# Gathers, dots and the first quad's loads placed elsewhere in a streaming-encoder block on one core

## The chip, the cores and the metric

The kernel runs on one core of one Trainium2 chip. The metric is the time of one execution in device microseconds (us); lower is better.

## What is computed

One residual block over 512 frames of width 1024, in float32: a norm, a combined projection, a pooling mixer and forgetting attention, an output projection, and then the part that matters here, a retrieval feed-forward layer (PEER), with 8 heads that each pick 16 of 16384 experts:

```
q = (ht @ w_query).reshape(T, 8, 2, 128)
s1, s2 = q[:, :, 0] . sub_keys[0], q[:, :, 1] . sub_keys[1]
v1, i1 = top_k(s1, 16);  v2, i2 = top_k(s2, 16)
top_s, top_pos = top_k(v1 + v2 over all 256 pairs, 16)
gates = softmax(top_s)
a = gelu(u_e . x)            for the 128 experts e that a frame picked
y = sum over e of gate_e * a_e * v_e
```

## The kernel before

Every float32 product on TensorE is made of three matmuls, of a high part (`wh`, `hh`, `Wh`) and a low part (`wl`, `hl`, `Wl`) of each operand. SyncE (SP) loads a weight chunk of 128x1024 into one of three `raw` buffers, ScalarE (ACT) copies it to `wh`, and POOL subtracts to get `wl` (line 508); in the last twelve chunks of `uT` VectorE (DVE) makes every second `wl` (line 1521). `wh` and `wl` have four buffers each. Chunk n of `raw` may be loaded only when `wl` of chunk n-3 is made, and `wh` of chunk n may be written only when TensorE is done with chunk n-4.

The 384 frames of tokens 128 to 511 are served densely: TensorE multiplies them with all 16384 rows of `uT`, in 128 steps of 128 experts. This text calls such a step an **up frame**; c counts them from 0 at `UP_W` (four early ones lie ahead), and c runs to 123. ScalarE takes the result through a gelu (line 715) and stores it in `a_dram`. Frames c = 64 to 111 are the **gate frames**: beside its 24 matmuls each has two groups of eight small matmuls (line 1066) that turn picked slots and gates into a dense matrix of gates, one group (even) after two of the frame's eight steps and one (odd) after six. VectorE makes the one-hot tiles `oh` of a group (lines 1485 and 1500; two buffers, so group g waits until TensorE is done with g-2), ScalarE scales the odd group's tile (line 750) and copies the results out (line 757). After the 128 up frames come 32 **quads**: TensorE multiplies gate times activation with `v`. The first quad needs `gt` and `wf`, loaded by `load_quad(0)`, a product on VectorE (`sent_product`, line 1530, and `kept_product`, 1540), and its high and low parts.

The other 128 tokens (and 32 of the 384) are served sparsely. POOL gathers the picked rows by indirect DMA (line 521) into a ring of `ROWS` = 8 buffers called `picked`, and VectorE makes 160 **dots** of them with the token's row in `wide` (line 1364): dots 0 to 31 with the 32 tokens' rows, then TensorE changes the rows in `wide` (line 982, the **change of rows**, after `UPS_FEW` frames of the second batch), then dots 32 to 159. Gather j may be issued only when dot j-8 is done, since it writes the same buffer.

What sets the order is written out by hand. On POOL each `wl` is followed by the gathers that `rows_after(n)` lists for that frame, and the next `wl` stands behind them. On VectorE `dots_to(n)` says how many dots are done by then: 38 within the retrieval (`DOTS_OF`), 5 and 6 more up to the gate frames, so 49; then `49 + (g+1) * GATE_DOTS // 96` after group g of the 96. Within a gate frame ScalarE's order is: scale the odd group, two copies out, gelu, and `hi_to`, the copy `wh` of the chunk four ahead, which waits for its load:

```python
if j >= DOTS + ROWS:
    pool.wait_ge(first_added, j - DOTS - ROWS + 1)
elif j >= ROWS:
    pool.wait_ge(dots_done, j - ROWS + 1)
```

```python
act.wait_ge(*landed(n))
if n >= SPLIT:
    act.wait_ge(w_used, n - SPLIT + 1)
```

Of the kernel before, what the change touches and what calls it, by code (L numbers as in the profile page):

```python
# [45 lines left out]
ROWS = 8  # L46
PICKS = PH * TOPK
FEW = 32
AT = DT - FEW
DOTS = FEW + PICKS  # L50
# [7 lines left out]
QUAD = 4  # L58
QUADS = NCH // QUAD
LOADS = 3  # L60
# [9 lines left out]
UP_REST = UP_GATE + UPS_GATE  # L70
CHUNK_GROUPS = GROUPS // UPS_GATE
TAIL_W = UP_W + UP_REST - UP_EARLY
UPS_FEW = 49
MOVE_UP, FEW_GELU = 8, 52
ROWS_W = 11
DOTS_RETR = FEW + 6
DOTS_WAIT, DOTS_SOFT = 5, 11
DOTS_GATE = DOTS_RETR + DOTS_SOFT
GATE_DOTS = 84
SPLITS_ON_POOL = True  # L80
PIECES = 8

# [10 lines left out]
def program(nc, xvT, wst, consts, w_pool, keysT, uT, u, v, out):  # L93
# [6 lines left out]
    with ctx:  # L100
# [87 lines left out]
        retr = ExitStack()  # L188
# [176 lines left out]
        def low_done(n):  # L365

            return v_lo if by_dve(n) else w_lo, sum(by_dve(m) == by_dve(n) for m in range(n + 1))

        def raw_of(n):

            s = (n - V_W) % VRAW
            return raw[:, n % RAW, :] if n < V_W else raw[:, (V_W + s) % RAW, :] if s < RAW else xraw[:, s - RAW, :]

        def landed(n):

            c = n - V_W
            return (raw_in[n % RAW], 16 * (n // RAW + 1)) if n < V_W else (v_in[c % VRAW], 16 * (c // VRAW + 1))

        def rows_after(n):

            c, gate, rest = n - UP_W, UP_GATE - UP_EARLY, UP_REST - UP_EARLY
            first = gate - ROWS_W
            tail = DOTS - first - GATE_DOTS
            retr = [j for j in range(first) if c == ROWS_W + j]
            gates = [first + i for i in range(GATE_DOTS) if c == gate + i * UPS_GATE // GATE_DOTS]
            last = [first + GATE_DOTS + i for i in range(tail) if c == rest + i * (NCH - UP_REST - 1) // tail]
            downs = [DOTS + i for i in range(PICKS) if n == (V_W + i - 2 if i >= ROWS else V_W - 2 + i // 2)]
            return retr + gates + last + downs
# [5 lines left out]
        def few_gates(q):  # L394

            return gbuf[:, KEPT - 1, QUAD * q:QUAD * q + QUAD, HALF - FEW:HALF]
# [4 lines left out]
        @block.sync  # L401
        def _(sp):
            def load_x(i):
                sp.dma_start(x[:, 2 * i:2 * i + 2, :], xT[:, 2 * i:2 * i + 2, :]).then_inc(in_x[i], 16)

            def load_first():
                sp.dma_start(raw[:, 0, 0:T], wst[0][:, 0:T]).then_inc(in_half, 16)
                sp.dma_start(xv[:, 0:N_VEC + T], xvT[:, 0:N_VEC + T]).then_inc(in_row, 16)
                sp.dma_start(raw[:, 0, T:], wst[0][:, T:]).then_inc(raw_in[0], 16)
                sp.dma_start(x[:, 1, :], xT[:, 1, :]).then_inc(in_x[0], 16)  # L410
                load_x(1)

            def load_quad(q):
                s, chunks = q % LOADS, slice(QUAD * q, QUAD * q + QUAD)
                if q == 0:
                    sp.wait_ge(oh_used, GROUPS)
                    for half in range(2):
                        sp.wait_ge(gp_stored[half], 16 * PIECES * (SENT // 2))
                elif q < LOADS:
                    sp.wait_ge(w_used, V_W)  # L420
                else:
                    sp.wait_ge(W_lo, 2 * (q - LOADS + 1))
                sp.dma_start(gt[s][:, :, :], g_dram[:, :, chunks, :].rearrange("h p c t -> p h (c t)"))\
                  .then_inc(gt_in[s], 16)
                for j in range(2):
                    sp.wait_ge(a_out[j], 16 * (q + 1))
                sp.dma_start(wf[s][:, :, :].rearrange("p (g c) t -> p g (c t)", g=2),
                             a_dram[2 * q:2 * q + 2].rearrange("g p c t -> p g (c t)")).then_inc(at_in[s], 16)

            def weights(n):  # L430
                if n < EARLY_W:
                    return wst[n]
                if n < QUERY_W:
                    return uT[n - EARLY_W]
                if n < UP_W:
                    return wst[EARLY_W + n - QUERY_W]
                return uT[UP_EARLY + n - UP_W] if n < V_W else v[n - V_W]

            load_first()
            for n in range(1, END_W):  # L440
                if n == 4:
                    sp.dma_start(wp[:, :, :], w_pool).then_inc(in_pool, 16)
                    sp.dma_start(keys[:, :, :], keysT).then_inc(in_keys, 16)
                c = n - V_W
                for q in range(QUADS):
                    if c == (1, 3, 5)[q] if q < LOADS else c == QUAD * q - 6:
                        load_quad(q)
                if RAW <= c < VRAW:
                    sp.wait_ge(x_free, 1)
                elif c >= VRAW:  # L450
                    sp.wait_ge(*low_done(n - VRAW))
                elif n >= RAW:
                    sp.wait_ge(*low_done(n - RAW))
                sp.dma_start(raw_of(n), weights(n)).then_inc(landed(n)[0], 16)
                if n in (1, 2):
                    load_x(n + 1)
                if n == 2:
                    sp.dma_start(cst[:, :], consts).then_inc(in_consts, 16)

            sp.wait_ge(dve_copied, 1)  # L460
            sp.dma_start(out[0], y[:, 0:D]).then_inc(stored, 16)
            for b in range(DB - 1):
                sp.wait_ge(dve_copied, b + 2)
                sp.wait_ge(act_copied, b + 1)
                sp.dma_start(out[1 + b], y[:, (1 + b) * D:(2 + b) * D]).then_inc(stored, 16)
            sp.wait_ge(dve_copied, DB + 1)
            sp.dma_start(out[DB][:, 0:T], y[:, DB * D:DB * D + T]).then_inc(stored, 16)
            sp.wait_ge(act_copied, DB)
            sp.dma_start(out[DB][:, T:D], y[:, DB * D + T:(DB + 1) * D]).then_inc(stored, 16)
            sp.wait_ge(stored, 16 * (TB + 1))  # L470
# [323 lines left out]
        def _(pe):  # L794
# [246 lines left out]

            ups_of(UP_EARLY, UPS_FEW)
            pe.wait_ge(dots_done, FEW)
            rows_to_wide(hh, hl, slice(0, FIRST))
            ups_of(UP_EARLY + UPS_FEW, UPS_RETR + UPS_SOFT - 1 - UPS_FEW)
            pe.wait_ge(sel_ready, 1)
# [75 lines left out]
        def _(dve):  # L1122
# [8 lines left out]
            def step(instruction):  # L1131

                nonlocal count
                count += 1
                instruction.then_inc(dve_done, 1)
# [39 lines left out]
            for what, i in in_turn:  # L1175
# [45 lines left out]
                if what == "norm":  # L1221
                    n, c = i, i // 2
# [94 lines left out]
                elif what == "score":  # L1317
                    c, r = i
# [21 lines left out]
                elif what == "scale":  # L1340
                    c, r = i
                    first, end = BLOCKS[r][0], BLOCKS[r][-1] + 1
# [25 lines left out]
            taken_dots = 0  # L1368

            def dots_to(n):  # L1370

                nonlocal taken_dots
                while taken_dots < n:
                    dot(taken_dots)
                    taken_dots += 1
# [104 lines left out]
            for g in range(GROUPS):  # L1480
# [8 lines left out]
                else:  # L1489
                    step(equal)  # L1490
                dots_to(DOTS_GATE + (g + 1) * GATE_DOTS // GROUPS)
                if g % 2:
# [40 lines left out]
            def kept_product(q):  # L1533

                chunks = slice(QUAD * q, QUAD * q + QUAD)
                for half in range(KEPT):
                    first = (SENT + half) * HALF
                    size = min(HALF, AT - first)
                    of = wf[q % LOADS][:, :, first:first + size]
                    dve.tensor_tensor(of, gbuf[:, half, chunks, 0:size], of, ALU.mult).then_inc(wf_ready, 1)  # L1540

            def weights_lo(q):

                dve.wait_ge(W_hi, 2 * (q + 1))
                dve.tensor_tensor(Wl[q % 2][:, :, AT:DT], few_gates(q), Wh[q % 2][:, :, AT:DT].bitcast(F32), ALU.subtract)\
                   .then_inc(W_lo, 1)
                dve.wait_ge(wf_ready, 3 * (q + 1))
                dve.tensor_tensor(Wl[q % 2][:, :, 0:AT], wf[q % LOADS][:, :, :], Wh[q % 2][:, :, 0:AT].bitcast(F32),  # L1548
                                  ALU.subtract).then_inc(W_lo, 1)

            late_splits = [n for n in range(TAIL_W, V_W) if by_dve(n)]
            left = DOTS - taken_dots
            for i, n in enumerate(late_splits):
                split_lo(n)
                dots_to(DOTS - left + (i + 1) * left // len(late_splits))
            dve.wait_ge(gp_used, FREE_BANKS + GROUPS)
            sent_product(0)
            kept_product(0)
            weights_lo(0)
            sent_product(1)  # L1560
            kept_product(1)
            for q in range(1, QUADS + 1):
                first = QUAD * (q - 1)
# [79 lines left out]
```

## Time and profile before

| what | us |
|---|---|
| median of 3 runs | 1438.64 (1436.23 to 1438.94) |
| the profiled execution | 1434.09 |
| its span in the trace | 1431.9 |
| TensorE (PE) busy | 1402.8 (98%) |
| VectorE (DVE) busy | 1113.4 (78%) |
| POOL busy | 973.5 (68%) |
| ScalarE (ACT) busy | 630.7 (44%) |

The trace is of the profiled execution alone. The rest of its time, 2.19 us, lies outside the span. A busy share is a mean over stages, and the stages differ: the up frames up to c = 63 end near 572 us, the gate frames near 843 us, the up frames near 890 us, and the quads fill the rest.

### The profile page before, as it was taken

What the parts mean: (1) busy time and instruction counts of PE and PEld (TensorE: products, weight loads), DVE (VectorE), ACT (ScalarE), POOL (GpSimd) and SP (SyncE); (2) the same over time, 40 slices, a digit from 0 to 9 for tenths busy, and PEclk for the clock granted to TensorE, in tenths of its full rate; (3) what the DMA queues carried; (4) which work ended last, traced back from release to release, by engine and by line L of the source; (5) the groups of instructions that cost most, each with busy time, mean ns of one, the idle gap of its engine ahead of it and who ended that gap; (6) DMA issues with size and microseconds to landing.
All of it is one profiled execution on the core that took longest, in us unless ns stands there. A gap on an engine that the chain in (4) does not pass through costs nothing.

```text
span 1431.9 us, 20825 instructions
## 1 busy us (share of the span) xinstructions
PE 1402.8 (98%) x7567; PEld 1246.0 (87%) x7567; DVE 1113.4 (78%) x1974; ACT 630.7 (44%) x1027; POOL 973.5 (68%) x559
## 2 busy tenths in 40 slices
PE   9999999999999979999999999799999999999998
PEld 7766788899999979999999999688888888888887
DVE  6688551699999994989888896777777776777775
ACT  6775453333433324666666652333333333333332
POOL 3421544346988859777677777588878888888883
PEclk9999999999999989999999999899999999999999
DMA  6321333236988959899999999988888888888883
GB/s 229 104 88 46 103 109 103 89 99 216 336 305 295 304 183 331 312 340 378 390 374 387 339 315 417 397 336 339 340 341 340 309 335 341 341 339 314 332 299 118
DMA packets 127098, 394.23 MB, mean 275 GB/s; under 512 B 12472, under 2 KB 28984, under 8 KB 127040
## 3 DMA queue, kind: packets, MB, share of 16 engines
q1 hardware_dynamic: 70384, 200.60, 39.2%
q0 software_dynamic: 41472, 151.01, 28.0%
q10 hardware_dynamic: 15184, 41.98, 7.5%
q8 instruction: 20, 0.33, 0.1%
q14 instruction: 38, 0.31, 0.1%
HBM read 351.57 MB, written 41.96 MB: 275 GB/s over the span
## 4 chain that ended last, share of the span: by engine, by line
PE 69%; DVE 22%; POOL 2%; DMA 2%; ACT 2%; issue 2%; DVEq 0%; ACTq 0%
PE bank L797 20%; PE bank L798 19%; PE bank L799 19%; PE bank L1066 6%; DVE picked L1364 4%; DVE hit L1431 1%; DVE hit L1436 1%; DVE ku L1391 1%; DVE ku L1398 1%; POOL wl L508 1%; DVE sc L1392 1%; POOL picked L521 1%; DMA raw<-v_dram 1%; DVE pos L1415 1%; DVE pos L1422 1%
## 5 line engine op out<-in xcount | busy, mean ns | idle before, releaser
L508 POOL TENSOR_TENSOR wl<-raw,wh 128x1024 fp32r<-128x1024 f32 x202 | 485.9, 2406 | 174.0 <-ACT wh L541 171.0
L797 PE MATMUL bank<-hh,wh 128*128 128x352 f32 (+1 forms) x1184 | 407.5, 344 | 9.6 <-POOL wl L508 7.8
L799 PE MATMUL bank<-hh,wl 128*128 128x352 f32 (+1 forms) x1184 | 396.4, 335 | 0.0
L798 PE MATMUL bank<-hl,wh 128*128 128x352 f32 (+1 forms) x1184 | 396.2, 335 | 0.0
L541 ACT ACTIVATE wh<-raw 128x1024 fp32r<-128x1024 f32 (+1 forms) x217 | 228.1, 1051 | 233.6 <-PE bank L799 139.7
L797 PE MATMUL bank<-wh,Wh 128*128 128x512 f32 x768 | 299.5, 390 | 2.4 <-DVE Wl L1548 2.4
L799 PE MATMUL bank<-wh,Wl 128*128 128x512 f32 x768 | 299.3, 390 | 0.0
L798 PE MATMUL bank<-wl,Wh 128*128 128x512 f32 x768 | 299.3, 390 | 0.0
L797 PEld LDWEIGHTS bank<-hh,wh 128*128 128x128 f32 x1184 | 224.5, 190 | 18.1 <-issue 8.9
L798 PEld LDWEIGHTS bank<-hl,wh 128*128 128x128 f32 x1184 | 225.0, 190 | 7.1 <-issue 0.2
L799 PEld LDWEIGHTS bank<-hh,wl 128*128 128x128 f32 x1184 | 223.6, 189 | 7.6
L521 POOL DMA_INDIRECT picked<-v_dram,picks x128 | 192.8, 1506 | 25.5 <-issue 20.2
L1364 DVE SCALAR_TENSOR_TENSOR picked<-picked,wide 128x1024 f32<-128x1024 f32 x160 | 194.0, 1213 | 13.1 <-DMA picked<-u_dram,picks 8.6
L521 POOL DMA_INDIRECT picked<-u_dram,picks x128 | 124.0, 969 | 106.6 <-DVE picked L1364 92.8
L797 PEld LDWEIGHTS bank<-wh,Wh 128*128 128x128 f32 x768 | 144.5, 188 | 33.0 <-issue 2.8
L798 PEld LDWEIGHTS bank<-wl,Wh 128*128 128x128 f32 x768 | 144.5, 188 | 30.0
L799 PEld LDWEIGHTS bank<-wh,Wl 128*128 128x128 f32 x768 | 144.4, 188 | 30.0
L1515 DVE SCALAR_TENSOR_TENSOR wide<-picked,pick_a,wide 128x1024 f32<-128x1024 f32 x128 | 163.7, 1279 | 0.6
L508 POOL TENSOR_TENSOR wl<-xraw,wh 128x1024 fp32r<-128x1024 f32 x54 | 129.8, 2403 | 49.3 <-ACT wh L541 48.6
L541 ACT ACTIVATE wh<-xraw 128x1024 fp32r<-128x1024 f32 x72 | 76.4, 1061 | 195.0 <-PE bank L799 180.7
L1485 DVE TENSOR_TENSOR oh<-bank,slotT 128x1024 f32<-128x1024 f32 x96 | 117.3, 1221 | 32.9 <-PE bank L1066 27.6
L715 ACT ACTIVATE act_a<-bank 128x352 f32<-128x352 f32 x124 | 57.3, 462 | 135.3 <-PE bank L799 129.8
(217 smaller groups left out, 1683.4 us busy)
## 6 DMA issues: line engine op xcount, KB each, us to landing
raw<-uT_dram SPq DMA_DIRECT2D x128, 512.0 KB, 5.9
xraw<-v_dram SPq DMA_DIRECT2D x72, 512.0 KB, 8.8
raw<-v_dram SPq DMA_DIRECT2D x56, 512.0 KB, 8.8
a_dram<-act_a ACTq DMA_DIRECT2D x64, 352.0 KB, 5.7
wf<-a_dram SPq DMA_DIRECT2D x32, 704.0 KB, 6.6
raw<-wst_dram SPq DMA_DIRECT2D x40, 512.0 KB, 3.3
gates_dram<-gbuf ACTq DMA_DIRECT2D x32, 512.0 KB, 7.7
gt<-gates_dram SPq DMA_DIRECT2D x32, 512.0 KB, 3.9
```

What stands on the lines that cost most here:

```text
L508: pool.tensor_tensor(wl[:, n % SPLIT, :], raw_of(n), wh[:, n % SPLIT, :].bitcast(F32), ALU.subtract).then_inc(w_lo, 1)
L521: pool.indirect_dma_start(out=picked[:, j % ROWS, :], out_offset=None, in_=u if j < DOTS else v_rows, in_offset=bass.IndirectOffsetOnAxis( ...
L541: act.activation(wh[:, n % SPLIT, part], raw_of(n)[:, part], ACT.Copy).then_inc(w_hi, 1)
L715: act.activation(a_of(j), bank[n % 2][:, 0:AT], ACT.Gelu).then_inc(out_done, 1)
L797: pe.matmul(dst, ah, bh, start=start, stop=False)
L798: pe.matmul(dst, ah, bl, start=False, stop=False)
L799: return pe.matmul(dst, al, bh, start=False, stop=stop)
L1066: last = pe.matmul(bank[GP + of % 2][:, t * P:(t + 1) * P], oh[:, of % 2, 1, t, :], oh[:, of % 2, 0, t, :], start=True, stop=True)
L1364: dve.scalar_tensor_tensor(picked[:, j % ROWS, :], picked[:, j % ROWS, :], 1.0, wide[:, :], ALU.mult, ALU.mult, accum_out=few_a[:, 0, j:j ...
L1391: step(dve.max_index(ku[:, n, 0:8], kv[:, n, 0:8], sc[:, 8 * hg + n, b, :]))
L1485: equal = dve.tensor_tensor(oh[:, s], bank[IOTA_BANK][:, 0:P].unsqueeze(1).unsqueeze(1).broadcast_to(both), slotT[:, 0:2, at].unsqueeze(3) ...
L1515: dve.scalar_tensor_tensor(wide[:, :], picked[:, j % ROWS, :], pick_a[:, i:i + 1], wide[:, :], ALU.mult, ALU.add).then_inc(first_added, 1)
```

## The change

Four edits, each a matter of order. (1) Gathers 40 and up no longer stand one behind each frame from c = 51 on, but two behind each of frames 56 to 63, so 56 are issued ahead of the gate frames where 53 were; the change of rows comes one frame later. (2) 90 gathers and 90 dots stand beside the gate frames where 84 did. (3) The loads of the first quad stand ahead of the load of frame 120 in SP's queue, not behind that of the first chunk of `v`. (4) The product of the first quad stands ahead of the last six dots on VectorE.

```diff
-UPS_FEW = 49
+UPS_FEW = 50
 MOVE_UP, FEW_GELU = 8, 52
-ROWS_W = 11
+ROWS_W, ROWS_AGAIN = 11, 56
 DOTS_RETR = FEW + 6
 DOTS_WAIT, DOTS_SOFT = 5, 11
 DOTS_GATE = DOTS_RETR + DOTS_SOFT
-GATE_DOTS = 84
+GATE_DOTS = 90
+DOTS_LATE = 6
...
             c, gate, rest = n - UP_W, UP_GATE - UP_EARLY, UP_REST - UP_EARLY
-            first = gate - ROWS_W
+            before = FEW + ROWS
+            first = before + 2 * (gate - ROWS_AGAIN)
             tail = DOTS - first - GATE_DOTS
-            retr = [j for j in range(first) if c == ROWS_W + j]
+            retr = [j for j in range(first) if c == (ROWS_W + j if j < before else ROWS_AGAIN + (j - before) // 2)]
             gates = [first + i for i in range(GATE_DOTS) if c == gate + i * UPS_GATE // GATE_DOTS]
...
                 for q in range(QUADS):
-                    if c == (1, 3, 5)[q] if q < LOADS else c == QUAD * q - 6:
+                    if c == (-4, 3, 5)[q] if q < LOADS else c == QUAD * q - 6:
                         load_quad(q)
...
             late_splits = [n for n in range(TAIL_W, V_W) if by_dve(n)]
-            left = DOTS - taken_dots
+            left = DOTS - DOTS_LATE - taken_dots
             for i, n in enumerate(late_splits):
                 split_lo(n)
-                dots_to(DOTS - left + (i + 1) * left // len(late_splits))
+                dots_to(DOTS - DOTS_LATE - left + (i + 1) * left // len(late_splits))
             dve.wait_ge(gp_used, FREE_BANKS + GROUPS)
             sent_product(0)
             kept_product(0)
+            dots_to(DOTS)
             weights_lo(0)
```

From `rows_after` on, line numbers of the changed kernel stand two or three higher.

POOL before, at the end of the plain up frames and the start of the gate frames (the rows with x2 begin at c = 64; each `wl` row is one frame):

```order
129 L508 TENSOR_TENSOR wl<-raw,wh 128x1024
130 L521 DMA picked<-u_dram,picks 128x1024
131 L508 TENSOR_TENSOR wl<-raw,wh 128x1024
132 L521 DMA picked<-u_dram,picks 128x1024
133 L508 TENSOR_TENSOR wl<-raw,wh 128x1024
134 L521 DMA picked<-u_dram,picks 128x1024 x2
135 L508 TENSOR_TENSOR wl<-raw,wh 128x1024
136 L521 DMA picked<-u_dram,picks 128x1024 x2
137 L508 TENSOR_TENSOR wl<-raw,wh 128x1024
138 L521 DMA picked<-u_dram,picks 128x1024 x2
139 L508 TENSOR_TENSOR wl<-raw,wh 128x1024
140 L521 DMA picked<-u_dram,picks 128x1024
```

POOL in the changed kernel, from frame 50 on (row 106 is gather 39; the x6 are frames 51 to 56):

```order
105 L510 TENSOR_TENSOR wl<-raw,wh 128x1024
106 L523 DMA picked<-u_dram,picks 128x1024
107 L510 TENSOR_TENSOR wl<-raw,wh 128x1024 x6
108 L523 DMA picked<-u_dram,picks 128x1024 x2
109 L510 TENSOR_TENSOR wl<-raw,wh 128x1024
110 L523 DMA picked<-u_dram,picks 128x1024 x2
```

Six frames go by without a gather, and then each has two; in the gate frames seven of eight now have two gathers, where three of four had.

SP before, at the end of `uT` and the start of `v`:

```order
17 L454 DMA raw<-uT_dram 128x1024 x124
18 L454 DMA raw<-v_dram 128x1024
19 L423 DMA gt<-gates_dram 128x4x256
20 L427 DMA wf<-a_dram 128x2x704
21 L454 DMA raw<-v_dram 128x1024 x2
```

SP in the changed kernel, the same place:

```order
17 L456 DMA raw<-uT_dram 128x1024 x120
18 L425 DMA gt<-gates_dram 128x4x256
19 L429 DMA wf<-a_dram 128x2x704
20 L456 DMA raw<-uT_dram 128x1024 x4
21 L456 DMA raw<-v_dram 128x1024 x3
```

The quad's two loads are now issued ahead of five weight loads that stood ahead of them.

## Rows read from the trace of the kernel before

**Rows 1.** Busy time by stretch: us, busy per engine (instructions), PEclk, DMA share, GB/s
```profile
400.00:440.00 40.00, 40.00 (x250) 40.00 (x250) 38.85 (x126) 14.59 (x20) 33.76 (x20) 1.00 0.90 310
...
495.00:572.00 77.00, 66.24 (x387) 65.42 (x386) 56.93 (x154) 27.11 (x38) 56.24 (x34) 0.91 0.74 256
572.00:843.00 271.00, 269.28 (x1915) 268.99 (x1914) 241.97 (x317) 176.78 (x384) 194.31 (x134) 1.00 0.96 354
843.00:890.00 47.00, 47.00 (x297) 47.00 (x296) 35.55 (x55) 15.73 (x22) 39.36 (x31) 1.00 1.02 397
890.00:905.00 15.00, 5.62 (x36) 4.87 (x36) 7.63 (x7) 4.28 (x6) 6.60 (x4) 0.73 1.03 416
```

**Rows 2.** Waits of PE, whole span: who for whom, us in total, times, longest
```profile
PE bank L797 <- POOL wl L508: 7.8, 1, 7.8
PE bank L1080 <- ACT act_a L715: 7.0, 1, 7.0
...
PE wide L982 <- DVE picked L1364: 1.6, 1, 1.6
```

**Rows 3.** Timeline of POOL, 517 to 605: start, us, instruction [idle before, releaser]
```profile
517.88 0.96 POOL L521 DMA_INDIRECT picked<-u_dram,picks  x1 [15.33 <-DVE picked L1364]
...
568.70 2.42 POOL L508 TENSOR_TENSOR wl<-raw,wh 128x1024 fp32r<-128x1024 f32 x1
...
573.51 2.36 POOL L508 TENSOR_TENSOR wl<-raw,wh 128x1024 fp32r<-128x1024 f32 x1
...
598.37 0.96 POOL L521 DMA_INDIRECT picked<-u_dram,picks  x1 [1.91 <-DVE picked L1364]
...
602.14 2.40 POOL L508 TENSOR_TENSOR wl<-raw,wh 128x1024 fp32r<-128x1024 f32 x1
```

**Rows 4.** Timeline of DVE, 516 to 597: dots 32 and 35, group 9 and its dot
```profile
516.40 1.20 DVE L1364 SCALAR_TENSOR_TENSOR picked<-picked,wide 128x1024 f32<-128x1024 f32 x1
...
528.78 1.21 DVE L1364 SCALAR_TENSOR_TENSOR picked<-picked,wide 128x1024 f32<-128x1024 f32 x1
...
595.74 1.23 DVE L1485 TENSOR_TENSOR oh<-bank,slotT 128x1024 f32<-128x1024 f32 x1 [0.87 <-PE bank L1066]
596.88 1.21 DVE L1364 SCALAR_TENSOR_TENSOR picked<-picked,wide 128x1024 f32<-128x1024 f32 x1
```

**Rows 5.** Timeline of PE, 567 to 601: transposes, first group, groups 8 and 9
```profile
567.15 0.82 PE L1032 MATMUL bank<-cst,sel 128*128 128x128 f32 x6
...
574.85 1.15 PE L1066 MATMUL bank<-oh 128*128 128x128 f32 x8 [1.72 <-DVE oh L1500]
...
597.46 1.05 PE L1066 MATMUL bank<-oh 128*128 128x128 f32 x8
...
600.28 1.05 PE L1066 MATMUL bank<-oh 128*128 128x128 f32 x8
```

**Rows 6.** Timeline of ACT, 570 to 605: slots saved; a high part, a scaling
```profile
570.49 0.85 ACT L738 ACTIVATE slotT<-bank 128x384 f32<-128x384 f32 x2
...
602.75 1.05 ACT L541 ACTIVATE wh<-raw 128x1024 fp32r<-128x1024 f32 x1
603.70 1.27 ACT L750 ACTIVATE oh<-oh,slotT 128x128 f32<-128x128 f32 x4
```

**Rows 7.** Loads of raw, issue to landing: 520 to 560, then 572 to 843
```profile
DMA to landing us min/median/max: 3.2/5.2/7.0
...
DMA to landing us min/median/max: 3.4/6.3/8.4
```

**Rows 8.** Waits of all engines, 572 to 846
```profile
POOL picked L521 <- DVE picked L1364: 69.7, 49, 2.3
```

**Rows 9.** Timeline of PE, 899 to 905: last transposes, first quad
```profile
899.89 1.97 PE L1080 MATMUL bank<-cst,xv 128*128 128x128 f32 x8 [6.95 <-ACT act_a L715]
904.29 0.79 PE L797 MATMUL bank<-wh,Wh 128*128 128x512 f32 x1 [2.43 <-DVE Wl L1548]
```

**Rows 10.** DMA issues, 872 to 895: name, queue, count, KB, median us to landing
```profile
raw<-v_dram SPq DMA_DIRECT2D x3, 512.0 KB, 14.9
```

## The prediction

> **What bounds the kernel now.** I first read the busy time by stretch. TensorE is busy nearly all the time: 250 matmuls in 40 us of plain up frames [rows 1], so 0.16 us each and 3.84 us for a frame of 24. It loses time in two places only: 10.8 of 77 us between 495 and 572, and 9.4 of 15 us from 890 to 905 [rows 1]. The list of its waits names them: 7.8 us for a `wl` of POOL, 1.6 us for the dots ahead of the change of rows, and 7.0 us for a gelu at the start of `v` [rows 2]; behind that the first quad waited 2.43 us more [rows 9]. In the 271 us of gate frames TensorE loses 1.7 us [rows 1], and its groups of eight come every 2.82 us [rows 5], a frame every 5.63. Everything else fits in that beat. So far the change aims at the two right places.
>
> Then I read what the gate frames live on. POOL waits there 49 times for dots, 69.7 us in all [rows 8]; that costs nothing as long as POOL stays far enough ahead. How far is read from one frame. Gather 64, the first behind `wl` of frame 70, waited for dot 56, which VectorE makes in group 9 [rows 3, 4]; `wl` of frame 71 began at 602.14 and ended at 604.5 [rows 3]. Only then may SP load frame 74. With the median landing of 6.3 us [rows 7] it is there at 610.8. ScalarE wants it right after the gelu of frame 70. It made the high part of frame 72 at 602.75 [rows 6], two frames earlier in its order, so it comes to 74 at 602.75 + 11.26 = 614.0. The slack is 3.2 us. And ScalarE stands in order: behind that copy comes the scaling of the next frame's odd group [rows 6], without which TensorE can't go on.
>
> **The change, part by part.** *Gathers issued ahead of the gate frames, 56 in place of 53, and 90 beside them.* By code, the last gather of gate frame k needs 48 + ceil(1.875 (k+1)) dots done, and VectorE has 49 + floor(1.875 (k+1)) after the last group of that frame: in seven frames of eight it needs the very last dot of its own frame. Before, 45 + ceil(1.75 (k+1)) were needed. For frame 70, that is gather 69, dot 61, group 13, in place of gather 65, dot 57, group 10. Three groups of 2.82 us: POOL comes 8.4 us later, and the slack was 3.2. The load of frame 74 then starts at 612.9 and ScalarE stands still until 618.5 where it was to be free at 614.0.
>
> This closes a ring. Last dot of frame k, 0.28 us until POOL starts, gather 0.96, `wl` 2.40 [rows 3], the load, high part 1.05, scaling 1.27 [rows 6], odd group of frame k+1 on TensorE 1.05 [rows 5], one-hot of the odd group of frame k+2, which waited for it, 1.14 until the dot may start, dot 1.21 [rows 4]. Without the load that is 9.36 us, with three handoffs of 0.05 (as from the end of group 7 to the one-hot [rows 4]) 9.5 us. The ring spans two frames, which now take 11.26 us together; it stays hidden only while the load lands within 1.8 us. Loads take 5.2 us in the median of 520 to 560, 6.3 in the gate frames, at least 3.2 [rows 7]. The stretch will move fewer bytes a second than the 354 GB/s of now, since each frame moves about the same in more time, so I take 5.6, nearer the lighter stretch: 15.1 us for two frames, 7.55 for one, 1.93 more than now. Times 47 frames (the first starts free): **+91 us**. With 4.4 us it is +62, with 6.3 it is +107.
>
> The page "DMA: Bandwidth & Descriptors" of the Trainium skill (Anatomy of one DMA) fits a transfer as 2.0 us plus its bytes over 436 GB/s, which makes 3.2 us of a 512 KB load; the rows show that as their smallest value and far more in the middle. By the page the two frames take 12.7 us and this term is +34.
>
> *TensorE's clock.* The ring makes TensorE stand idle for some 4 us in every 15. After its 6.95 us wait a group of eight took 1.97 us [rows 9] where it takes 1.05 at full clock [rows 5], the lower of its two levels; after the wait of 1.72 us at 574.85 it took 1.15 [rows 5]. One such group lies in the ring per two frames: 0 to 0.92 us, at most +22 in all. Between the two waits seen I take half, **+11 us**. The page "TensorE: Matmul & The Clock Gate" of the Trainium skill (A second HAM failure mode) says that frequent short idles between groups of matmuls keep the clock going down and up; by it the term would be the whole +22.
>
> *The stall at the change of rows.* Gather 40 waited 15.33 us for dot 32 [rows 3, 4], and frame 52's `wl` stood behind it: the 7.8 us. In the changed kernel gathers 40 to 42 find their dots done, but gather 43, behind frame 57, waits for dot 35, begun at 528.78 [rows 4]: it starts at 530.3, `wl` of frame 58 ends at 533.7, some 2 us late for TensorE. From there POOL needs 4.81 us a frame with two gathers [rows 3], more than TensorE's 3.84, so frames 59 to 62 are POOL's: frame 62 starts at 552.9 and ends at 556.8, 10 us before the transposes of now at 567.15 [rows 5]. Part is given back at once: `wl` of frame 63 ends at 557.7, the load of 66 lands at 563.3, and ScalarE must copy it before it saves the slots, so at 564.4 in place of 570.49 [rows 6]. That is 6 us; I take **-5 us** at the first group, between 0 and -10. The frame that `UPS_FEW` adds covers the 1.6 us wait and is in that.
>
> *Six more dots beside the gate frames.* 6 x 1.21 us on VectorE, busy 242 of 271 us there [rows 1], and six more gathers of 0.96: hidden by TensorE's beat, and still by the ring's. At most 7 us if the cover were gone.
>
> *The first quad.* To be had are 7.0 us, 2.4 us and the low clock after them (0.92, and some 0.7 in the first quad): 11 us. Against that, six dots of some 1.3 us now stand ahead of the first low part, and the loads of frames 120 to 123 stand behind 1.2 MB in SP's queue. Loads behind these two took 14.9 us [rows 10]; a frame's load has three frames, 11.5 us, for itself, 1.05 and 2.40, so up to 7 us late. Between -11 and +7 I take **-4 us**, as the queue is emptier by the nine tail gathers that were moved away.
>
> Sum: -5 + 91 + 11 - 4 = +93 on the profiled execution's 1434.09, so 1527.1; the median of the runs lies 4.55 above that execution, so **1532 us**.
>
> **The rivals.** *The ring doesn't bind, 9%.* If VectorE or POOL has 5 us more slack than one frame shows, the change keeps only its two repairs: -5 - 4, so 1430 us, faster. It decides at a shift of POOL of 3.2 us against my 8.4. For it: POOL's waits have been harmless so far [rows 8]. Against it: the counts come from the code, and gather 64 did wait for its dot.
> *Short loads, 6%.* At the 3.2 us that some loads took [rows 7], 12.7 us for two frames: +34 - 5 - 4, 1464 us. It needs an idle queue; but each load starts beside a gather.
> *Long loads and a low clock throughout, 7%.* At 7.0 us, the maximum of 520 to 560, and 0.92 for each low group: 17.4 us, +145 - 9, 1575 us or more.
> *The repairs and a few lost us cancel, 2%*: 1438 us. That gathers don't move at all is excluded by the order of POOL.
>
> **How the numbers follow.** The forecast has 76%. Its own range goes from loads of 4.4 us and no clock loss, with -8 and -8 at the repairs (+46, 1485), to loads of 6.3 us and the low clock with +4 in sum at the repairs (+133, 1572). The rivals left out hold 9, 6, 2 and most of 7, some 20 or a little more. Slower by over 0.2%, about what a measurement of this kernel can tell from no change: 76 + 6 + 7 = 89%; within it 2%; faster 9%.
>
> **What would show it.** Right: TensorE's busy share in the gate frames near 75%, the stretch about 360 us long where it was 271; ScalarE's waits for loads of `uT` there, none now, at 4 to 5 us in at least every second frame; the odd group waiting for the scaling; loads near 5.6 us; the frame of first group near 570. Wrong: gate frames of 5.63 us with POOL's waits for dots longer but nobody behind them. Wrong in size: the ring there, but another landing time or none of the low clock.

## The result and the profile after

| | before | changed |
|---|---|---|
| median of 6 runs, us | 1437.18 | 1506.95 (1504.44 to 1519.49) |
| span of the profiled execution, us | 1431.9 | 1503.1 |

The change makes the kernel slower: 1.0497 times the time of before, 95% interval 1.046 to 1.0534. The prediction said slower, 1532 us within 1485 to 1572.

Four marks on TensorE split the 71.2 us by which the span grew: the first and the last group of eight in the gate frames, the first matmul of the first quad, and the end. The timeline of TensorE in the changed kernel has the first three as:

```profile
573.21 1.15 PE L1068 MATMUL bank<-oh 128*128 128x128 f32 x8 [1.25 <-DVE oh L1502]
...
917.85 1.15 PE L1068 MATMUL bank<-oh 128*128 128x128 f32 x8 [1.30 <-ACT oh L752]
...
975.10 0.52 PE L799 MATMUL bank<-wh,Wh 128*128 128x512 f32 x1 [2.60 <-DVE Wl L1550]
```

| stretch | before | changed | difference |
|---|---|---|---|
| start to first group | 574.85 [rows 5] | 573.21 | -1.6 |
| first to last group | 267.4 (to 842.22) | 344.6 | +77.3 |
| last group to first quad | 62.1 (to 904.29 [rows 9]) | 57.3 | -4.8 |
| first quad to the end | 527.6 | 528.0 | +0.4 |

So all of the loss lies in the gate frames. The busy times by stretch, in the columns of [rows 1]:

```profile
495.00:572.00 77.00, 67.24 (x394) 65.37 (x392) 59.95 (x155) 28.47 (x41) 54.69 (x34) 0.94 0.81 279
572.00:912.00 340.00, 283.91 (x1871) 274.39 (x1872) 244.17 (x321) 175.81 (x375) 195.72 (x135) 0.96 0.82 281
```

TensorE was busy 269 of 271 us there before [rows 1] and is now busy 284 of 340. The traffic is down to 281 GB/s where the same stage moved 354 before: bandwidth is not what it is short of there, it waits. For whom, the list of waits of 572 to 912 says (who for whom, us, times, longest):

```profile
POOL picked L523 <- DVE picked L1366: 142.5, 48, 9.4
DVE oh L1487 <- PE bank L1068: 95.0, 74, 5.8
ACT wh L543 <- DMA raw<-uT_dram: 85.6, 35, 5.7
...
PE bank L1068 <- ACT oh L752: 53.9, 28, 4.8
```

Every engine waits for the next one. POOL for a dot (69.7 us before [rows 8]), VectorE for TensorE, ScalarE for a load of `uT` (not once in the gate frames before), TensorE for ScalarE's scaling (not once before). That is how a ring looks in a list of waits: none of the four rows names the limit alone, each is the wait that one engine has in the round.

One round can be followed in the timelines. POOL, ScalarE, TensorE, VectorE and POOL again:

```profile
601.73 0.94 POOL L523 DMA_INDIRECT picked<-u_dram,picks  x1 [0.85 <-DVE picked L1366]
602.69 2.40 POOL L510 TENSOR_TENSOR wl<-raw,wh 128x1024 fp32r<-128x1024 f32 x1
...
611.05 1.06 ACT L543 ACTIVATE wh<-raw 128x1024 fp32r<-128x1024 f32 x1 [2.93 <-DMA raw<-uT_dram]
612.01 1.26 ACT L752 ACTIVATE oh<-oh,slotT 128x128 f32<-128x128 f32 x4
...
613.40 1.90 PE L1068 MATMUL bank<-oh 128*128 128x128 f32 x8 [2.08 <-ACT oh L752]
...
615.34 1.23 DVE L1487 TENSOR_TENSOR oh<-bank,slotT 128x1024 f32<-128x1024 f32 x1 [2.94 <-PE bank L1068]
616.48 1.21 DVE L1366 SCALAR_TENSOR_TENSOR picked<-picked,wide 128x1024 f32<-128x1024 f32 x1
...
617.97 0.93 POOL L523 DMA_INDIRECT picked<-u_dram,picks  x1 [4.26 <-DVE picked L1366]
```

The gather at 601.73 waited for the last dot of its frame; `wl` of frame 69 ended at 605.09 and freed the buffer for the load of frame 72, which ScalarE had at 611.05 after standing 2.93 us; the scaling and the group of TensorE followed at once, then the one-hot and the dot, and at 617.97 the gather two frames on: 16.2 us for two frames, where TensorE's own work takes 11.3. This group took 1.90 us in place of 1.05: the granted clock was 0.50 in 613.8 to 616.8, the lower level.

Ahead of the gate frames the repair is smaller than its stall was. In POOL's timeline gather 43 is the one that waits now:

```profile
532.35 0.94 POOL L523 DMA_INDIRECT picked<-u_dram,picks  x1 [7.93 <-DVE picked L1366]
533.30 2.35 POOL L510 TENSOR_TENSOR wl<-raw,wh 128x1024 fp32r<-128x1024 f32 x1
```

and TensorE pays 3.86 us for it, where it paid 7.8 [rows 2], and 4.74 us more for ScalarE's slots, which stood behind the load of frame 66:

```profile
535.79 0.66 PE L799 MATMUL bank<-hh,wh 128*128 128x352 f32 x1 [3.86 <-POOL wl L510]
...
568.79 0.55 PE L1034 MATMUL bank<-cst,sel 128*128 128x128 f32 x3 [4.74 <-ACT slotT L740]
```

### The profile page after: what moved, and what is told of

Same layout as the page of the kernel before. It is cut to its first block, busy times and chain, and to the rows that moved or that the text cites. A ratio compares the mean times of both kernels' runs of the same rounds, so it can differ in the third digit from the quotient of the medians.

```text
span 1503.1 us, 20825 instructions
## 1 busy us (share of the span) xinstructions
PE 1423.8 (95%) x7567; PEld 1255.9 (84%) x7567; DVE 1127.7 (75%) x1974; ACT 634.3 (42%) x1027; POOL 973.3 (65%) x559
## 4 chain that ended last, share of the span: by engine, by line
PE 51%; DVE 24%; DMA 9%; POOL 6%; issue 5%; ACT 4%; DVEq 0%; ACTq 0%; SPq 0%
PE bank L799 15%; PE bank L801 15%; PE bank L800 15%; DMA raw<-uT_dram 9%; DVE picked L1366 6%; POOL wl L510 4%; PE bank L1068 2%; POOL picked L523 2%; ACT oh L752 2%; DVE hit L1433 1%; DVE hit L1438 1%; ACT wh L543 1%; DVE ku L1400 1%; DVE ku L1393 1%; DVE sc L1394 1%
## 5 line engine op out<-in xcount | busy, mean ns | idle before, releaser
L799 PEld LDWEIGHTS bank<-hh,wh 128*128 128x128 f32 x1184 | 228.0, 193 | 16.5 <-issue 6.6
L801 PEld LDWEIGHTS bank<-hh,wl 128*128 128x128 f32 x1184 | 226.8, 192 | 7.6
L1068 PE MATMUL bank<-oh 128*128 128x128 f32 x768 | 108.7, 286 | 56.5 <-ACT oh L752 55.2
```

What stands on the lines that cost most here:

```text
L799: pe.matmul(dst, ah, bh, start=start, stop=False)
L801: return pe.matmul(dst, al, bh, start=False, stop=stop)
L1068: last = pe.matmul(bank[GP + of % 2][:, t * P:(t + 1) * P], oh[:, of % 2, 1, t, :], oh[:, of % 2, 0, t, :], start=True, stop=True)
```

## The experiments

Theory R is the ring, as predicted. Theory T, its rival: six more dots and gathers beside the gate frames, or their traffic, are what slow them. Times are medians; the ratio is to the kernel before on the same chip. "Stretch" is first to last group.

**Slack in dots.** Three runs change only how many gathers are issued ahead of the gate frames, a fourth only how many stand beside them. The slack is what VectorE has done after the last group of a frame less what POOL's last gather of that frame needs: 0 dots in seven frames of eight of the changed kernel, 1 with 55 gathers ahead, 2 with 54, 4 with 52.

```diff
-ROWS_W, ROWS_AGAIN = 11, 56
+ROWS_W, ROWS_AGAIN = 11, 57
```

> Edit: the pairs of gathers start behind frame 57 in place of 56, so 54 gathers and not 56 are issued ahead of the gate frames; all else as in the changed kernel. Theory R (the ring: the last gather of a gate frame waits for the last dot of its own frame, so the load of the chunk three ahead starts too late for ScalarE's copy, and the odd group's scaling stands behind that copy): the last gather now needs two dots fewer, two groups or 5.6 us earlier; against the kernel before POOL is 2.8 us later, inside the slack of 3.2 us. Gate frames back at 5.6 us, the stretch from first to last group 267 to 272 us (345 in the changed kernel), ScalarE's waits for loads there under 10 us in all, and the whole run 1420 to 1430 us, faster than before, since both repairs stay. Rival T (it is the six more gathers and dots beside the gate frames, or the traffic they add, that slow them): they are all still there, so the stretch stays near 345 us and the run near 1507 us.

Measured: 1424.27 us, 0.9924 (0.9899 to 0.9949). The stretch is 270.5 us (566.04 to 836.50). In its list of waits from 568 to 836 TensorE's wait for the scaling is down from 53.9 to 1.5 us, and ScalarE's is small:

```profile
POOL picked L523 <- DVE picked L1366: 64.8, 41, 4.9
...
ACT wh L543 <- DMA raw<-uT_dram: 7.9, 8, 1.3
```

All 90 dots and gathers were still there. Theory T falls.

```diff
-ROWS_W, ROWS_AGAIN = 11, 56
+ROWS_W, ROWS_AGAIN = 11, 58
```

> Edit: the pairs start behind frame 58, so 52 gathers are issued ahead of the gate frames. Theory R: four dots of slack more than in the changed kernel, POOL no later than before; stretch 267 us, run 1416 to 1428 us, at or a few us below the run with 54, as frames 56 and 57 have no gathers that wait for dots. Rival T: near 1507 us.

Measured: 1416.68 us, 0.9874 (0.9847 to 0.9901), the fastest median of this study: the stretch is 267.4 us, the first group comes at 562.54, 12.3 us earlier than before, and the first quad 56.9 us after the last group.

```diff
-GATE_DOTS = 90
+GATE_DOTS = 84
```

> Edit: 84 gathers and dots beside the gate frames, as before, but still 56 gathers ahead of them. Theory R: the last gather needs 48 + ceil(1.75 (k+1)) dots and VectorE has 49 + floor(1.75 (k+1)), so in three frames of four it is again the last dot of its own frame; the stretch stays long, 320 to 345 us, a little shorter than with 90 as one frame in four has a dot to spare and not one in eight; run 1480 to 1510 us. Rival T: as before, 267 us, run 1425 to 1440 us.

Measured: 1513.31 us, 1.0559 (1.0517 to 1.0602), a stretch of 337.6 us (571.96 to 909.59). With as many gathers beside the gate frames as before, 70 of the 77 us of loss are there; theory T falls a second time. The frames gained 7 us, but six more gathers and dots are back in the tail: the way to the first quad is 64.1 us long (to 973.74), 6.9 more than in the changed kernel, and the rest of the run 4.8 us longer. So the run missed the upper end of what was expected by 3 us.

```diff
-            first = before + 2 * (gate - ROWS_AGAIN)
+            first = before + 2 * (gate - ROWS_AGAIN) - 1
```

> Edit: the changed kernel with 55 gathers ahead of the gate frames in place of 56 (frame 63 has one). Theory R in numbers: the changed kernel's ring took 14.67 us for two frames (344.6 us over 47). With 55 the last gather of a frame waits for a dot one group of 2.82 us earlier, so the ring is 11.85 us long for two frames against TensorE's own 11.26: 0.3 us more a frame, +14 us over the stretch, 281 us, up to 295 with the scatter of the landings; with some gain ahead of it the run comes to 1430 to 1450 us, between the runs with 54 (1424) and 56 (1507) and much nearer to that with 54. A theory in which the slack is eaten up evenly would put it half way, near 1465 us.

Measured: 1455.06 us, 1.0106 (1.0077 to 1.0134), stretch 301.9 us (571.71 to 873.57). It lies between the runs with 54 and 56 gathers, but 7 us beyond what I expected of the stretch and 5 of the run. The traced execution took 1464.49 us, 9 more than the median, so its stretch is a long one for this kernel. Half way between the stretches with 54 and 56 would be 307.5 us, so this run does not tell the ring from a slack that is eaten up evenly. The expectation took over the landing time of the changed kernel. From the end of `wl` to the start of the high part that waited for its load three frames on, 37 such loads of the changed kernel take 3.2 to 8.2 us, median 4.6, mean 4.7, at 281 GB/s; 26 of this run take 4.3 to 8.6, median 5.8, mean 6.1, at 326 GB/s:

```profile
575.00:850.00 275.00, 255.59 (x1737) 249.79 (x1737) 223.26 (x295) 161.05 (x344) 180.72 (x126) 0.98 0.93 326
```

Only loads that somebody waited for are in these means, more of the long ones in this run; the packets of all loads show the step too, from issue to the last packet 4.2 us in the mean in the changed kernel and 5.4 here. From the first to the last group there are 47.5 frames, so the changed kernel takes 344.6 / 23.75 = 14.5 us for two, not the 14.67 of the expectation. 14.5 - 2.8 + 1.4 = 13.1 us for two frames gives 311 us, above the 301.9. Loads were longer where the ring was shorter and the traffic higher: the ring takes back part of what it is given. That the traffic is the reason is argued, not shown.

**Where the load hangs in.** POOL, SP and VectorE stay as in the changed kernel; only ScalarE's order in a gate frame moves.

```diff
-                hi_to(n + SPLIT)
+                if not UP_GATE <= j < UP_REST - 1:
+                    hi_to(n + SPLIT)
...
                                    scale=slotT[:, 2, GROUP * odd + t:GROUP * odd + t + 1]).then_inc(oh_scaled, 1)
+                hi_to(UP_W + j - 1 - UP_EARLY + SPLIT)
```

> Edit: the changed kernel, but in the gate frames ScalarE makes the high part of the chunk four ahead after the scaling of the next frame's odd group, not ahead of it. Nothing of POOL, VectorE or SP moves. Theory R: the load and the high part leave the ring; what is left (dot, gather, wl ends 0.4 us ahead of TensorE's need) about fits the beat of 5.63 us, so the stretch is 267 to 285 us and the run 1424 to 1445 us; POOL still waits for dots in nearly every frame. If the ring ran through wl to TensorE instead, and not through the load, the stretch would stay near 345 us and the run near 1507 us; rival T says the same.

Measured: 1462.37 us, 1.0173 (1.014 to 1.0205), stretch 301.0 us (571.57 to 872.60). More than half of the 77 us is back, with POOL as late as before, so the load on ScalarE is what most of the loss went through. But 34 us are not back, and the run is 17 us above what was expected. The waits from 572 to 872 say why:

```profile
POOL picked L523 <- DVE picked L1368: 100.1, 49, 9.2
ACT wh L543 <- DMA raw<-uT_dram: 86.8, 33, 6.1
...
PE bank L1070 <- ACT gbuf L761: 17.8, 13, 3.0
```

ScalarE stands for the loads as long as before; behind it now stand the copies out, for which TensorE waits in the frame after. The next run puts the high part behind them too.

```diff
-                hi_to(UP_W + j - 1 - UP_EARLY + SPLIT)
...
                        .then_inc(gp_used, 1)
+                hi_to(UP_W + j - 1 - UP_EARLY + SPLIT)
                 up(j)
```

> Edit: as the run before, but the high part of the chunk four ahead stands behind both copies out of the next gate frame as well, just ahead of its gelu. The run before lost 17.8 us in 13 waits of TensorE for copies out that stood behind a load. Theory R (what is late is the load, and whoever stands behind its wait on ScalarE passes that on): the copies out no longer do, ScalarE comes to the load a whole frame later; stretch from first to last group 267 to 280 us (301 in the run before, 345 in the changed kernel), run 1425 to 1442 us. Rival W (POOL's own lateness, wl of the next frame ending right when TensorE needs it, is what cost the run before its 25 us): the stretch stays near 300 us and TensorE waits for wl in the gate frames.

Measured: 1450.14 us, 1.0083 (1.0067 to 1.01), stretch 286.3 us (573.28 to 859.60). ScalarE's waits for loads are down to 20.9 us in 16 times (575 to 870), TensorE's for the scaling at 12.5 in 10, and it has no wait for `wl` there, so rival W falls. Against what was expected the stretch is still 6 us too long and the run 8 us too slow. Each step away from the load gives time back, 345, 301, 286 us, where slack in dots gives it all: the cause is the late dot, the load on ScalarE the main way by which it reaches TensorE. The last 19 us over 267 were not taken apart further.

**The first quad.** Three runs on the kernel before, without any gather moved.

```diff
-                    if c == (1, 3, 5)[q] if q < LOADS else c == QUAD * q - 6:
+                    if c == (-4, 3, 5)[q] if q < LOADS else c == QUAD * q - 6:
```

> Edit on the kernel before: only the first quad's loads stand ahead of the load of frame 120. Theory Q (TensorE's 7.0 us at the start of v have two causes in a row: the load of v's second and third chunk behind the quad's two big loads, for which ScalarE stood 11.3 us, and then the product, which needs all dots): the first goes, the second stays. Gelu 123 some 3 us earlier, first quad 2 to 4 us earlier, run 0.1 to 0.3% faster (1433 to 1436). If instead the five weight loads now behind the quad's loads come late, TensorE waits for wl in frames 120 to 123 and the run is up to 7 us slower.

Measured: 1440.25 us, 1.002 (1.001 to 1.003): slower. ScalarE stood 10.9 us for the load of a late frame of `uT`, with a gelu behind it, and TensorE waited for that gelu:

```profile
877.79 1.06 ACT L541 ACTIVATE wh<-raw 128x1024 fp32r<-128x1024 f32 x1 [10.89 <-DMA raw<-uT_dram]
...
879.35 0.63 PE L797 MATMUL bank<-hh,wh 128*128 128x352 f32 x1 [5.33 <-ACT act_a L715]
```

At the end it waited 4.29 us for the gelu in place of 6.95 [rows 9]. What the quad gains, the last frames pay: the way from the last group to the first quad is 66.6 us, 4.5 more than before.

```diff
             kept_product(0)
+            dots_to(DOTS)
             weights_lo(0)
```

> Edit on the kernel before: only the first quad's product stands ahead of the last six dots. Theory Q: the product's wf landed at 892.0, 0.7 us after the last dot of before, so it can't start earlier; the six dots then stand behind it and ahead of the low part: first quad 0 to 4 us later, run same to 0.3% slower (1436 to 1441). A rival in which the product's place alone frees ScalarE gives 2 to 5 us faster.

With it go `DOTS_LATE = 6` and its two uses, as in the change. Measured: 1436.54 us, 1.0005 (0.9992 to 1.0018): no difference. TensorE's 6.95 us wait became one of 6.80 for the dots:

```profile
889.88 1.23 DVE L1531 TENSOR_TENSOR wf<-gt,wf 128x1024 f32<-128x1024 f32 x1 [3.68 <-DMA wf<-a_dram]
...
899.51 1.97 PE L1081 MATMUL wide<-cst,xv 128*128 128x128 f32 x8 [6.80 <-DVE picked L1365]
```

The last run has both edits, loads and product, on the kernel before:

```diff
+                    if c == (-4, 3, 5)[q] if q < LOADS else c == QUAD * q - 6:
...
+            dots_to(DOTS)
             weights_lo(0)
```

> Edit on the kernel before: both, the loads and the product; no gather moves. Theory Q: as in the changed kernel, whose way from the last group to the first quad was 4.8 us shorter: run 4 to 6 us faster, 1431 to 1434 (0.3 to 0.4%). If the gain there came from the nine gathers that left the tail, it is under 2 us here.

Measured: 1438.59 us, 1.0013 (1.0001 to 1.0025). The expected 4 to 6 us are not there in the whole run, but they are in the way: from the last group to the first quad it takes 57.4 us (844.38 to 901.81), 4.6 less than before. Behind that way they are given back, most of it by the second quad. Its loads were issued at 898, less than 4 us ahead of the first quad, where before they went out more than 13 us ahead. VectorE waited for them, and TensorE, after other work of VectorE, for the low part:

```profile
909.72 1.23 DVE L1531 TENSOR_TENSOR wf<-gt,wf 128x1024 f32<-128x1024 f32 x1 [8.04 <-DMA wf<-a_dram]
...
925.35 0.79 PE L798 MATMUL bank<-wh,Wh 128*128 128x512 f32 x1 [6.43 <-DVE Wl L1549]
```

With the clock at its lower level for 10 us from 921 on, the rest of this run takes 536.3 us in place of 527.6. The changed kernel has no such wait behind its first quad. So theory Q was right about the way and wrong about the run. What spares the changed kernel the second wait was not taken apart; it also has its gathers moved, with nine fewer in the tail. The next run asks what moved gathers do alone. It is the run with pairs from frame 58 (18 gathers in the tail in place of 23), with the first quad's loads and product back in their old places:

```diff
-                    if c == (-4, 3, 5)[q] if q < LOADS else c == QUAD * q - 6:
+                    if c == (1, 3, 5)[q] if q < LOADS else c == QUAD * q - 6:
...
-DOTS_LATE = 6
+DOTS_LATE = 0
...
-            dots_to(DOTS)
             weights_lo(0)
```

> Edit: the run with pairs from frame 58 without the two edits of the first quad (its loads and its product stand as in the kernel before, no late dots). Theory Q2, after the three quad runs showed no gain alone: the quad's loads cost frames 120 to 123 what they give the quad, unless gathers leave the tail. So here (14 + 4 gathers in the tail in place of 23) the quad's edits matter: way from last group to first quad 59 to 62 us (62.1 before, 56.9 with the edits), run 1418 to 1424 us, 2 to 5 us slower than with them. If the gathers that left the tail did it all, the run is as with the edits, 1415 to 1418 us.

Measured: 1422.4 us, 0.9893 (0.9871 to 0.9916). The way from last group to first quad is 59.1 us (830.44 to 889.55), 3.0 less than before; with the edits it is 56.9. So fewer tail gathers give some 3 us by themselves, and the edits 2 more in the trace. The medians differ by 5.7 us, but they were not timed side by side, and the intervals of the two ratios overlap (0.9871 to 0.9916 here, 0.9847 to 0.9901 with the edits): that the edits gain anything in the whole run is not shown.

```diff
-GATE_DOTS = 90
+GATE_DOTS = 96
```

> Edit: the run with pairs from frame 58 with 96 gathers and dots beside the gate frames, one a group. Theory R: 44 + 2 (k+1) dots needed of 49 + 2 (k+1), so five to spare, no ring; VectorE needs about 5.1 us of each 5.6 us frame. The tail loses six more gathers and the dots end sooner: 0 to 3 us faster than with 90, 1413 to 1418 us. If VectorE is the bound with a dot in every group, the stretch is longer than 267 us and the run up to 10 us slower.

The edit is on the run with pairs from frame 58. Measured: 1417.56 us, 0.9856 (0.9834 to 0.9877), no different from 90. The first quad comes 52.3 us after the last group (832.64 to 884.96), 4.6 us sooner, but the stretch is 270.2 us and the second quad then waits 4.3 us for its low part: given back at both sides.

## Why the prediction came out as it did

**The ring: right.** The count of dots said that POOL would wait for the last dot of its own frame, that the load three frames on would come late, and that ScalarE would pass it on with the scaling; the round at 601.73 shows each link, and undoing the count by two dots (1424.27) or moving the copy away from the scaling (stretch 301 us) undoes the loss in whole or in part. Two of its signs came out weaker than said: TensorE is busy 84% of the stretch, not 75, and ScalarE waits 35 times for 2.4 us in the mean, not for 4 to 5.

**Its size: the landing was mis-sized.** The prediction had +91 us from loads of 5.6 us, and +11 us for the clock; measured are +77.3 for both together. The mis-sized term is the landing: 4.7 us in the mean in place of 5.6. 9.5 + 4.7 = 14.2 us for two frames, and with 0.2 us for the clock 14.4, where 14.5 were measured; predicted were 15.1, and 15.6 with the clock. I had argued that the load would be shorter as the traffic fell, and then taken a value close to the busy stretch of before. The page "DMA: Bandwidth & Descriptors" of the Trainium skill (Anatomy of one DMA) would make 3.2 us of a 512 KB load. It gives its fit for DMAs of the GpSimd path, and these loads are SyncE's. The shortest here is 3.2 us, the middle half as much again, so the trace stands between the page and my number.

**The clock: less than half.** Of TensorE's groups of eight in the whole stretch, four took 1.90 to 2.08 us and one 1.31, of 29 that had waited for ScalarE; the others took 1.15, full clock. Some 4 us in these groups, not 11. The granted clock fell seven times in the stretch, for 27 us in all, and in the rest of that time it was the up matmuls that ran slow, 0.50 us in place of 0.32 from 586.5 on. How much of that reached the ring was not taken apart. The page "TensorE: Matmul & The Clock Gate" of the Trainium skill (A second HAM failure mode), by which I would have had 22, describes falls that do happen here, but seldom: seven in nearly 24 rounds, and the granted clock of the stretch is 0.96.

**Ahead of the gate frames: -1.6 us in place of -5.** Gather 43 waited for dot 35 as said, but started at 532.35, not 530.3, since that dot began at 530.86 and not at 528.78 [rows 4]; the load of frame 66 reached ScalarE at 567.30, not 563.3. The 10 us that TensorE was to be ahead were given back by ScalarE's wait for that load, as the prediction described, only more so.

**The first quad: -4.8 us, predicted -4.** The size is right, its reason only in part. The prediction laid the gain to the two edits and set the nine moved tail gathers against the longer queue. Alone the edits shorten the way by 4.6 us, but the second quad then pays, which the prediction had left out, and the run gains nothing (1.0013); without the edits, the moved gathers of the run with 52 ahead bring 3 us. So the -4 met its number partly by luck.

**The rivals.** "The ring doesn't bind" had put the point at 3.2 us of delay. With 54 gathers the count puts POOL 2.8 us later than before and the ring all but gone (a stretch of 270.5 us); with 55, 5.6 us later, it binds. The run of 1424.27 us comes near what that rival would have given (1430).

## What to carry to other kernels

A hand-made order with a ring of buffers has a slack that can be counted: what the drainer has done at that place, minus what the filler needs done. Count it before issuing more ahead; moving issues earlier eats it, and here 4 dots cost nothing in the gate frames, 2 cost 3 us, 1 cost 34 (in a slow execution of its kernel), and 0 cost 77.

Follow a late event to the first engine that stands in order in front of something else's input. Here it was a load waited for by ScalarE, and it was cheaper to issue two gathers fewer than to reorder everybody behind it.

The same change with pairs from frame 58 is 1.3% faster than before where the change as made is 5% slower: a good repair and a bad constant came in one edit, and only runs with one part each told them apart.

## What the runs showed that was not expected

The time of a 512 KB load in this rhythm is longer where the traffic is higher, if not strictly. From issue to the last packet, over all loads of the stretch, it takes 4.2 us in the mean at 281 GB/s (changed kernel), 5.4 at 326 (55 gathers ahead), 6.1 at 335 (high part behind the copies out), 5.8 at 354 (before) and 6.0 at 368 (52 ahead). If the traffic is the reason, a chain of waits through such a load is damped by it.

TensorE's clock fell in or right behind waits for the scaling of 1.9, 2.1, 2.2, 1.9, 4.8, 3.7 and 2.2 us, and did not at others of 3.1, 2.7 and 2.5 us, so the length of the one wait ahead does not tell whether it will:

```profile
640.98 2.07 PE L1068 MATMUL bank<-oh 128*128 128x128 f32 x8 [2.22 <-ACT oh L752]
...
686.79 1.15 PE L1068 MATMUL bank<-oh 128*128 128x128 f32 x8 [3.14 <-ACT oh L752]
```

A ninth buffer of `picked`, which would lengthen the slack by a dot without moving a gather, was not tried: this kernel's other tensors leave no room for its 4096 bytes in a partition of SBUF.
